# The order of TensorE's products in the expert chunks of a two-layer mixture-of-experts trunk

**Trace summary.** How to read it: one execution, slowest core, us unless ns; L and a number is a source line. 1 busy time by engine, 2 the same in 40 slices (tenths; PEclk the granted TensorE clock), 3 DMA queues, 4 the chain that set the end, 5 groups by cost and what they waited for, 6 DMA issues and landing times.

```text
span 1082.6 us, 14818 instructions
## 1 busy us (share of the span) xinstructions
PE 924.0 (85%) x5692; PEld 547.9 (51%) x5692; DVE 371.1 (34%) x915; ACT 237.0 (22%) x568; POOL 178.9 (17%) x214
## 2 busy tenths in 40 slices
PE   5999999975888876888999999997499887778886
PEld 3665555533555533554555646553355554445544
DVE  0288551264111111113427855225511111111135
ACT  2210454060111110111220035604211111012114
POOL 3200000003233322221020000000322222222200
PEclk9999999996999999999999998999699999889998
DMA  9993270386999999997994316129599999899951
GB/s 318 378 373 118 98 305 7 121 366 229 400 413 414 414 412 412 411 395 275 408 370 183 117 52 279 78 89 368 200 387 411 415 413 413 329 415 411 413 223 59
DMA packets 80899, 321.93 MB, mean 297 GB/s; under 512 B 13358, under 2 KB 25990, under 8 KB 57536
## 3 DMA queue, kind: packets, MB, share of 16 engines
q1 hardware_dynamic: 66016, 295.72, 69.0%
q0 software_dynamic: 14816, 25.29, 6.5%
HBM read 321.46 MB, written 23.59 MB: 319 GB/s over the span
## 4 chain that ended last, share of the span: by engine, by line
PE 67%; DMA 13%; DVE 6%; SPq 6%; ACT 5%; issue 2%; POOLq 0%; POOL 0%; ACTq 0%; DVEq 0%
PE ps L1177 15%; PE ps L916 11%; DMA ring<-in_w_up 8%; PE ps L1192 8%; PE ps L1130 8%; PE ps L919 4%; PE ps L888 3%; PE ps L844 2%; DMA arena<-u_rows,row_idx 2%; SPq L611 2%; PE ps L1185 2%; SPq L604 2%; ACT arena L1450 1%; DMA y_pairs<-tail,row_idx 1%; DMA ring<-in_w_mod 1%
## 5 line engine op out<-in xcount | busy, mean ns | idle before, releaser
L1177 PE MATMUL ps<-ring,tail 128*64 128x256 f32 x1760 | 206.1, 385 | 9.7 <-DMA ring<-in_w_up 7.8
L1177 PEld LDWEIGHTS ps<-ring,tail 128*64 128x64 f32 x1760 | 144.7, 139 | 82.5 <-issue 25.6
L1923 DVE TENSOR_TENSOR arena<-arena,ps 128x128 f32<-128x128 f32 x68 | 19.5, 287 | 366.0 <-ACT arena L1485 366.0
L916 PE MATMUL ps<-uT,ring 128*128 128x384 f32 x352 | 118.0, 492 | 2.0 <-ACT uT L1327 2.0
L1192 PE MATMUL ps<-ring,krow 128*64 128x512 f32 x408 | 104.7, 632 | 3.0 <-issue 2.1
L741 POOL DMA_INDIRECT y_pairs<-tail,row_idx x58 | 57.8, 997 | 290.0 <-ACT tail L1510 283.8
L916 PEld LDWEIGHTS ps<-uT,ring 128*128 128x128 f32 x352 | 67.3, 192 | 46.0 <-issue 3.1
L1510 ACT ACTIVATE tail<-ps 128x512 f32<-128x512 f32 x58 | 34.6, 597 | 190.5 <-PE ps L1192 190.5
L736 POOL DMA_INDIRECT arena<-u_rows,row_idx x66 | 69.0, 1046 | 36.3 <-issue 20.1
L1640 DVE SCALAR_TENSOR_TENSOR arena<-arena,dw 128x414 f32<-128x414 f32 x118 | 67.6, 644 | 0.0
L1485 ACT ACTIVATE arena<-ps 128x128 f32<-128x128 f32 x68 | 18.9, 278 | 214.8 <-PE ps L1177 197.6
(11 more groups left out here) (281 smaller groups left out, 1070.9 us busy)
## 6 DMA issues: line engine op xcount, KB each, us to landing
ring<-in_w_gate SPq DMA_DIRECT2D x55, 1024.0 KB, 17.7
ring<-in_w_up SPq DMA_DIRECT2D x55, 1024.0 KB, 22.4
ring<-in_w_down SPq DMA_DIRECT2D x55, 1024.0 KB, 23.5
ring<-in_w_mod SPq DMA_DIRECT2D x10, 3072.0 KB, 10.6
arena<-in_w_gate SPq DMA_DIRECT2D x13, 1024.0 KB, 16.1
arena<-in_w_up SPq DMA_DIRECT2D x13, 1024.0 KB, 19.7
arena<-in_w_down SPq DMA_DIRECT2D x13, 1024.0 KB, 19.3
ring<-in_w_in SPq DMA_DIRECT2D x8, 1536.0 KB, 18.1
```

Of the source, the lines that this page charges most:

```text
L916: last = mm(ps[:, bank, 0:T], slot[s][:, k, c:c + P], uT[:, k, :], start=(k == 0), stop=(k == KD - 1))
L1177: last = mm(ps[W * half:W * (half + 1), b, 0:2 * P].rearrange("p (j f) -> p j f", j=2), xc[:, b, k, :], gate_up_w[s][:, :, k, half * P:(ha ...
```

**Starting point.**

- time, median of 3 runs: 1084.93 us (1080.55 to 1085.47)
- span of the profiled execution: 1082.6 us
- PE busy: 924.0 us, 85%
- DVE, ACT, POOL busy: 34%, 22%, 17%
- gate and up (L1177), 2176 matmuls: 254.5 us
- down (L1192), 408 matmuls: 104.7 us
- turning rows (L1185) / hidden rows (L1239): 43.0 / 20.4 us
- PE idle before the hidden rows' turn (L1239): 42.9 us
- mean DMA rate over the span: 297 GB/s

**Reference program.**

```python
def hier_moe(u, p):
    ...
    e_sel = jnp.take_along_axis(e_logits, g_idx[:, :, None], axis=1)[:, 0]
    top_v, top_i = lax.top_k(e_sel, TOP_K)
    w = g_w * jax.nn.softmax(top_v, axis=-1)
    ...
    h = jax.nn.silu(jnp.einsum('nd,edf->nef', t, p['w_gate'])) * jnp.einsum('nd,edf->nef', t, p['w_up'])
    y = jnp.einsum('nef,efd->nd', h * comb[:, :, None].astype(h.dtype), p['w_down'])
    return y.reshape(B, L, D)
```

**Change tried.**

`gate_up` can now do a part of its eight steps over k. TensorE's order in a chunk becomes: turn the rows of the chunk after next (now in front of the hidden rows' turn), turn the hidden rows, do the first two of eight steps of the next chunk's gate and up, do down, then the other six steps. The waits for the next chunk's weights and rows stand in front of the first two steps. The loop over further chunks and the other engines' programs are as before.

```diff
--- before.py
+++ after.py
@@ -89,6 +89,7 @@
 SLOT_USE, XBUF_USE = use_numbers(SLOT_OF), use_numbers(XBUF_OF)
 STEPS_64 = -(-T // W) - 1
 BIG = 1e30
+AHEAD = 2
 
 
 PP = 8
@@ -1170,14 +1171,15 @@
                 wait(urow_ready, l, 6)
                 wait(idx_ready, l, 1)
 
-                def gate_up(b, s, sig):
-
-                    for k in range(KD):
+                def gate_up(b, s, sig, ks=range(KD)):
+
+                    for k in ks:
                         for half in range(2):
                             last = mm(ps[W * half:W * (half + 1), b, 0:2 * P].rearrange("p (j f) -> p j f", j=2),
                                       xc[:, b, k, :], gate_up_w[s][:, :, k, half * P:(half + 1) * P],
                                       start=(k == 0), stop=(k == KD - 1), tile_position=(0, W * half))
-                    last.then_inc(sig.sem, 1)
+                    if ks[-1] == KD - 1:
+                        last.then_inc(sig.sem, 1)
 
                 def turn_x(b, buf, sig):
 
@@ -1210,13 +1212,14 @@
                     wait(xc_ready, l, i - 1)
                     turn_x(i % 2, b, x_turned)
 
-                def main_gate_up(i):
+                def main_gate_up(i, ks):
 
                     s = SLOT_OF[i]
-                    wait(gate_up_loaded[s], l, SLOT_USE[i])
-                    wait(xc_ready, l, i + 1)
-                    wait(h_ready, l, i - 1)
-                    gate_up(i % 2, s, gu_ready)
+                    if ks[0] == 0:
+                        wait(gate_up_loaded[s], l, SLOT_USE[i])
+                        wait(xc_ready, l, i + 1)
+                        wait(h_ready, l, i - 1)
+                    gate_up(i % 2, s, gu_ready, ks)
 
                 def late_places():
 
@@ -1231,14 +1234,16 @@
                     main_x(first + 1)
                     if first == 0:
                         late_places()
-                    main_gate_up(first)
+                    main_gate_up(first, range(KD))
                     for i in range(first, end):
                         b = i % 2
+                        if i + 2 < end:
+                            main_x(i + 2)
                         wait(h_ready, l, i + 1)
                         wait(hT_ready, l, i - 1)
                         tr(ps[:, 2 + 5 * b, 0:P], hrow[:, b, :], ident).then_inc(h_turned.sem, 1)
-                        if i + 2 < end:
-                            main_x(i + 2)
+                        if i + 1 < end:
+                            main_gate_up(i + 1, range(AHEAD))
                         s = SLOT_OF[i]
                         wait(down_loaded[s], l, SLOT_USE[i])
                         wait(hT_ready, l, i + 1)
@@ -1250,7 +1255,7 @@
                         else:
                             down(b, s, down_done)
                         if i + 1 < end:
-                            main_gate_up(i + 1)
+                            main_gate_up(i + 1, range(AHEAD, KD))
 
                 main_chunks(0, SPLIT)
```

**Effect.** New time over old: 1.0065, so slower.

| | before | changed |
|---|---|---|
| time, median | 1084.14 us (1080.55 to 1085.47, 5 runs) | 1090.1 us (1089.31 to 1092.36, 5 runs) |
| ratio | | 1.0065, 95% interval 1.0048 to 1.0082 |
| span of the profiled execution | 1082.6 us | 1088.3 us |

A forecast was written before the change was run, and what follows sets the result against it. The prediction took the weight stream, not TensorE, to pace the chunk stage. Adding 3 us at the list's ends and 1.9 us at the loop's entry, against perhaps 1 us gained, gave about 4 us more: 1088.5 us, range 1079 to 1095.

The forecast's parts named there:

- The weight stream sets the pace: Chunk stage: DMA engines are fully taken up (share 1.02, 415 GB/s), so a faster TensorE only runs dry earlier.
- The saving of a chunk: TensorE in each chunk: about 0.6 us less, 35 us over 58 chunks, if TensorE set the pace.
- Down behind the landing: End of the list, both layers: the previous chunk's down falls after the last in_w_up landing, 1.5 us each, 3 us together.
- The loop's entry: Entry to the loop over further chunks: down delays it; in the second layer this holds the stream back, 1.9 us.
- less 1 us: Stretches where TensorE is not dry: perhaps 1 us gained, set against the added costs.
- Within 0.5%: Whole kernel: time within 0.5% of before, chance 0.53; slower by over 0.5% had 0.32, faster 0.15.

**Why it came out slower, and where the prediction held.**

**The main cause.** Each layer's end of the expert list became 4.3 to 4.4 us longer: 22.7 to 22.8 us instead of 18.4 us from the start of chunk 29's gate and up to the products after the list (chunks 29 and 30 are the last two). There TensorE waits for the last weights, and the new order puts a down product that is ready behind a quarter of the next chunk's gate and up (two of its eight steps), whose weights have not landed. With the old order put back for the last five chunks of the list alone, the kernel took 1084.94 us, the time of before (ratio 1.0001, 0.9988 to 1.0014); with it put back ahead of the loop alone it still took 1090.02 us. The profile counts 8.7 us for the two ends, less 0.6 and 2.0 us by which chunk 29's products began earlier in the stage: 6.1 us, beside 6.0 us between the medians.

**The weight stream sets the pace: right.** The prediction said that the saving per chunk would only make TensorE run dry earlier, that is, wait for weights sooner. The chunk did become shorter, 6.35 us against 6.83 us, while the DMA engines stayed at a busy share of 1.02 and 414 GB/s against 415 GB/s, and TensorE's waits for the last of a chunk's gate and up weights (`in_w_up`) in the first layer's experts rose from 3.9 us (4 times) to 14.2 us (11 times). With half of each `w_gate` and `w_down` left unloaded the changed order was 27.4 us faster than the order before with the same halves left out (1035.96 us against 1063.4 us). The gain exists, and the stream takes it. The Trainium skill, "DMA: Bandwidth & Descriptors", section "Bandwidth", has 425 GB/s for a 16 MB load of one core; this case's plain stretches of 30 us show 411 to 416 GB/s. The saving of a chunk was forecast at 0.6 us and measured 0.48 us: TensorE's work in a chunk fills 6.35 us.

**Down behind the landing: the right mechanism, the wrong size.** The prediction saw that down of the chunk before would stand behind the landing of the next chunk's weights, and priced this at 1.5 us at the end of each layer's list, one down product less the copy in front of it. It measured 4.3 us in the first layer, made up of three parts. Down of chunk 28 between the quarter and the rest of chunk 29: 1.71 us (6.08 us from the start of chunk 29 to its hidden rows' turn, against 4.37 us). Down of chunk 29 now also waits for the weights of chunk 30, 1.32 us, which took the place of 0.43 us for the copy: 0.9 us net. And after these waits the granted clock was 0.72 instead of 1.00 (1.00 is 2.4 GHz), so the quarter and the first 7 matmuls of down 29 took 1.25 and 4.52 us instead of 0.91 and 3.17 us at full clock: 1.7 us. Where the clock stayed at 1.00, in the second layer of the kernel with the quarter alone moved, the end was 20.44 us, 2.0 us longer than before and not 4.3 us. The prediction counted one such hand-over at the end and at full clock; there are two, and in the changed kernel the clock falls in the second. The Trainium skill, "PSUM — Partial Sum Buffer", section "Engine vs sequencer instructions", says that matmuls start and complete in program order; the trace agrees: down 28 starts at 495.91 us, 0.91 us after the quarter that had waited 1.55 us for its weights.

**The order or the faster TensorE?** The quarter alone in front of down, without the earlier turn of the rows, leaves TensorE's 0.70 us wait in each chunk and saves nothing, and it took 1090.67 us (ratio 1.0061, 1.0038 to 1.0085). The whole change with the old order for the last five chunks ahead of the loop and at the end of the list took 1085.64 us (ratio 1.0002, 0.9986 to 1.0017), though its TensorE was as fast between the ends and waited for weights in both layers. So running dry earlier shows no cost here; what stands behind the last landings does.

**The loop's entry: not borne out.** The prediction charged 1.9 us in the second layer because the loop over further chunks would begin later and hold the stream back. It did begin 1.6 us later in the changed kernel, counted from the stage's start (146.92 us against 145.36 us), and 3.3 us later in the first layer. But with the loop's entry left as changed and the end of the list put back, the time was that of before. There the loop began 1.8 us later than before in the second layer and 3.0 us in the first, and chunk 29 began 1.0 us and 0.6 us later: a part of the delay is made up on the way, and the interval leaves 1.5 us at most for the rest.

**The sum.** 1088.5 us was forecast and 1090.1 us measured. The forecast's terms, 3 us for the two ends and 1.9 us for the loop's entry less 1 us, come to 3.9 us; on the 1084.93 us known then that is 1088.8 us, 0.3 us above the figure written. In the profile the ends cost 8.7 us, almost three times the 3 us, and the stretches ahead of them, put at 0.9 us more (1.9 less 1), were 2.6 us shorter. The two errors, 5.7 us and 3.5 us, pull opposite ways, so the forecast is closer than its parts by luck. "Within 0.5%" was called likeliest; it was 0.65% slower, 0.48 to 0.82% by the interval.

**What stays open.** In the second layer of the changed kernel chunk 29 began 2.0 us earlier in the stage, after a later loop entry; 1.9 us of that was there at the end of the loop. The changed kernel's loop ran in 32.8 us (927.09 to 959.88) at a granted clock of 1.00, that of before in 36.3 us (921.87 to 958.12) at 0.91. Whether the clock or slots that came free earlier brought the 2 us was not separated. What decides whether TensorE's clock falls after a wait is open too (last section).

**What to carry to other kernels.**

Before shortening an engine's idle time, look at what is fully busy in that stretch: a DMA share of 1.02 with TensorE at 27 us of 30 meant here that the saving turned into waits for weights. On an engine that works in program order, an operation that waits for a transfer holds up every ready one behind it. Ahead of the last five chunks this order showed no cost in the time; at the end of the list, where nothing behind it makes up the delay, it cost 4.3 us a layer, and leaving it out for the last five chunks brought the time back. Price such a hand-over for every step of the tail in which a transfer lands last, and add what TensorE's clock loses in the waits.

**What the runs showed of the hardware that was not expected.**

TensorE's granted clock fell after waits as short as 1.3 us, and not after all of them. In both layers of the changed kernel the clock was 0.72 over the 6.1 us from the quarter of chunk 30 on (in the first layer 0.50, its lower level of 1.2 GHz, from 504 to 506 us), after waits of 0.70 us and 1.32 to 1.37 us with only a turn of 0.33 us between them; in the second layer of the kernel with the quarter alone moved, where those waits were 0.70 us and 0.73 us, it stayed at 1.00. Seven matmuls of down took 4.52 to 4.86 us in the four ends of a list in which it fell in this way, and 3.17 us at full clock. There a wait on a late transfer cost more than its own length.

The length of the wait alone does not tell. In the second layer of the changed kernel the clock was 0.60 over the 4.3 us after one wait of 1.78 us (from 1014.7 us on), and 1.00 over the 3.5 us after a wait of 2.70 us (from 1006.5 us on). No run here separates what decides.
